# Expert weights of a two-layer block: one 1 MB transfer per chunk, or two of 512 KB

## The diff under test

Each chunk's load becomes two transfers of 512 KB, one for each half of 1024 columns. The first half is asked for when TensorE has used the first half of the place, the second when it has used the second. Each place has two semaphores, one for each half; the second one is a semaphore of an earlier stage, whose count at that point is added to what is waited for. ScalarE waits for each half by itself before it rounds that half. VectorE still takes a whole chunk after both high halves.

```diff
-        weights_in_e = [sem(f"expert_weights_in_{r}") for r in range(RING_E)]
+        weights_in_e = [(sem(f"expert_weights_in_{r}"), second) for r, second in
+                        enumerate((s_x, s_ctx, s_cols, S["gla_in"], S["kst_ready"], S["v_ready"]))]
+        landed_before = [(0, n) for n in (16, 16, 32, 2, len(GLA), 2 * (NTX + NTC))]
...
-            def load_weights(c, e):
-                sp.dma_start(ring_e[c % RING_E], io["we_stream"][bass.ds(e, 1), c, :, :].rearrange("a p n -> (a p) n")) \
-                    .then_inc(weights_in_e[c % RING_E], 16)
+            def load_weights(c, e, used):
+
+                for half in range(2):
+                    sp.wait_ge(weights_used_e, used + half)
+                    at = slice(half * KF, (half + 1) * KF)
+                    sp.dma_start(ring_e[c % RING_E][:, at],
+                                 io["we_stream"][bass.ds(e, 1), c, :, at].rearrange("a p n -> (a p) n")) \
+                        .then_inc(weights_in_e[c % RING_E][half], 16)
...
             for c in range(RING_E):
-                sp.dma_start(ring_e[c % RING_E], io["we_stream"][0, c]).then_inc(weights_in_e[c % RING_E], 16)
+                for half in range(2):
+                    at = slice(half * KF, (half + 1) * KF)
+                    sp.dma_start(ring_e[c % RING_E][:, at], io["we_stream"][0, c, :, at]) \
+                        .then_inc(weights_in_e[c % RING_E][half], 16)
...
-                    sp.wait_ge(weights_used_e, i * 2 * CHUNKS_E + (2 * c + 3))
-                    load_weights(c, e)
+                    load_weights(c, e, i * 2 * CHUNKS_E + (2 * c + 2))
                 e = sp.value_load(plan[0:1, bass.ds(i + 2, 1)], min_val=0, max_val=NE - 1)
                 for c in range(RING_E):
-                    sp.wait_ge(weights_used_e, i * 2 * CHUNKS_E + (2 * (CHUNKS_E + c) + 3))
-                    load_weights(c, e)
+                    load_weights(c, e, i * 2 * CHUNKS_E + (2 * (CHUNKS_E + c) + 2))
...
             def expert_high(c, half, used, landed):
-                if half == 0:
-                    act.wait_ge(weights_in_e[c % RING_E], landed)
+                act.wait_ge(weights_in_e[c % RING_E][half], landed_before[c % RING_E][half] + landed)
                 act.wait_ge(weights_used_e, used)
                 at = slice(half * D, (half + 1) * D)
                 nc.scalar.activation(ehigh[c % HIGH_E][:, at], ring_e[c % RING_E][:, at], ACT.Copy) \
```

More of the change, by code:

```diff
@@ L1893, in _ @@
             for r in range(HIGH_E, RING_E):
-                act.wait_ge(weights_in_e[r], n_blocks * (16 * CHUNKS_E // RING_E) + 16)
+                for half in range(2):
+                    act.wait_ge(weights_in_e[r][half],
+                                n_blocks * (16 * CHUNKS_E // RING_E) + (landed_before[r][half] + 16))
             act.sem_inc(S["moe_stored"], 1)
```

## The computation

```python
x_blk = h_pad[buf_tok].reshape(n_blocks, MOE_BLOCK, d)      # blocks of 128 rows, d = 1024

def expert_block(args):
    xb, e = args
    return (jax.nn.silu(xb @ w_g[e]) * (xb @ w_u[e])) @ w_d[e]   # 1024 -> 1536 -> 1024

y_blk = lax.map(expert_block, (x_blk, block_e)).reshape(-1, d)
```

## The kernel as it stood

| what | value |
|---|---|
| time, median of 3 runs | 3026.57 us (3026.47 to 3030.25) |
| the profiled execution's own time | 3026.51 us |
| its span | 3024.7 us |
| TensorE (PE) busy | 2842.6 us, 94% |
| VectorE (DVE) busy | 1808.8 us, 60% |
| ScalarE (ACT) busy | 1420.7 us, 47% |
| loads of expert weights | 294 of 1024.0 KB |
| expert low parts on VectorE (L2453) | 291, 666.8 us, 2319 ns each |
| expert high parts on ScalarE (L1832) | 582, 596.5 us, 1058 ns each |

### One profiled run, no edit

One profiled execution on the slowest core, in us unless ns is written; L12 is line 12 of the kernel. 1 busy time (PEld: TensorE's weight loads), 2 busy tenths in 40 slices (PEclk: granted clock), 3 DMA queues, 4 the chain that ended last, 5 costly groups with the idle time before them and its releaser, 6 DMA issues.

```text
span 3024.7 us, 35824 instructions
## 1 busy us (share of the span) xinstructions
PE 2842.6 (94%) x12878; PEld 2221.6 (73%) x12878; DVE 1808.8 (60%) x1942; ACT 1420.7 (47%) x1857; POOL 313.3 (10%) x317
## 2 busy tenths in 40 slices
PE   7999999995899999999998689999999989899999
PEld 1547888875777777777776568888877767788887
DVE  3435664364788888888888864544332884354432
ACT  2322333233677787777776543333223457433321
POOL 1200100032001000010014500000012221000000
PEclk9999999996999999999999799999999999899999
DMA  6920642323799998998988542222222110022222
GB/s 236 330 91 28 266 152 84 122 75 143 285 379 363 361 381 350 378 366 360 380 355 328 63 91 96 86 98 98 98 93 70 63 50 29 29 98 98 98 98 70
DMA packets 92833, 546.93 MB, mean 181 GB/s; under 512 B 9472, under 2 KB 21136, under 8 KB 34416
## 3 DMA queue, kind: packets, MB, share of 16 engines
q1 hardware_dynamic: 82016, 486.70, 43.4%
q0 software_dynamic: 10416, 58.53, 5.5%
q10 hardware_dynamic: 288, 0.15, 0.0%
HBM read 516.51 MB, written 41.42 MB: 184 GB/s over the span
## 4 chain that ended last, share of the span: by engine, by line
PE 73%; DVE 11%; issue 5%; ACT 4%; DMA 3%; POOL 1%; SPq 1%; DVEq 0%; ACTq 0%; POOLq 0%
PE bank L408 41%; PE bank L346 6%; PE bank L1358 5%; PE bank L1362 4%; PE bank L1361 4%; DVE expert_low L2453 3%; DMA arena<-in_we_stream 2%; ACT expert_high L1832 1%; PE bank L1342 1%; PE bank L1623 1%; DVE expert_x_low L2538 1%; DVE arena L2555 1%; PE bank L1550 1%; PE bank L1631 1%; DVE arena L2582 1%
## 5 line engine op out<-in xcount | busy, mean ns | idle before, releaser
L2453 DVE TENSOR_TENSOR expert_low<-arena,expert_high 128x2048 fp32r<-128x2048 f32 x291 | 666.8, 2319 | 109.3 <-ACT expert_high L1832 92.4
L1832 ACT ACTIVATE expert_high<-arena 128x1024 fp32r<-128x1024 f32 x582 | 596.5, 1058 | 202.8 <-PE bank L1358 108.5
L835 DVE TENSOR_TENSOR weight_parts<-ring_pages,weight_parts 128x1024 fp32r<-128x1024 f32 x185 | 227.1, 1228 | 463.5 <-ACT weight_parts L827 462.5
L827 ACT ACTIVATE weight_parts<-ring_pages 128x1024 fp32r<-128x1024 f32 x185 | 196.2, 1061 | 410.8 <-PE bank L408 398.2
L408 PE MATMUL bank<-high_b,weight_parts 128*128 128x512 f32 x1168 | 372.2, 400 | 8.7 <-DVE weight_parts L835 6.5
L1358 PE MATMUL bank<-expert_high,expert_x_low 128*128 128x512 f32 x768 | 307.2, 400 | 7.0 <-DVE expert_low L2453 3.5
L1361 PE MATMUL bank<-expert_high,expert_x_high 128*128 128x512 f32 x768 | 300.5, 391 | 0.0
L1362 PE MATMUL bank<-expert_low,expert_x_high 128*128 128x512 f32 x768 | 300.4, 391 | 0.0
L408 PEld LDWEIGHTS bank<-high_b,weight_parts 128*128 128x128 f32 x1168 | 220.1, 190 | 68.8 <-issue 20.9
L408 PE MATMUL bank<-low_b,weight_parts 128*128 128x512 f32 x584 | 229.6, 393 | 0.0
L408 PE MATMUL bank<-high_g,weight_parts 128*128 128x512 f32 x608 | 217.8, 393 | 1.8 <-DVE low_g L2705 1.8
(11 more groups left out here) (505 smaller groups left out, 4525.3 us busy)
## 6 DMA issues: line engine op xcount, KB each, us to landing
arena<-in_we_stream SPq DMA_DIRECT2D x294, 1024.0 KB, 6.6
ring_pages<-in_wb_stream SPq DMA_DIRECT2D x93, 1024.0 KB, 4.8
ring_pages<-in_wa_stream SPq DMA_DIRECT2D x49, 1024.0 KB, 4.9
arena<-in_mod POOLq DMA_DIRECT2D x16, 1024.0 KB, 5.4
xbuf<-arena POOLq DMA_DIRECT2D x25, 512.0 KB, 15.9
arena<-xbuf SPq DMA_DIRECT2D x17, 512.0 KB, 7.3
ybuf<-arena SPq DMA_DIRECT2D x16, 512.0 KB, 2.6
arena<-kd SPq DMA_DIRECT2D x16, 256.0 KB, 17.4
```

The source lines that it names most:

```text
L827: nc.scalar.activation(high, src, ACT.Copy).then_inc(weights_high, 1)
L835: nc.vector.tensor_tensor(low, src, high.bitcast(F32), ALU.subtract).then_inc(weights_split, 1)
L1832: nc.scalar.activation(ehigh[c % HIGH_E][:, at], ring_e[c % RING_E][:, at], ACT.Copy) \
L2453: nc.vector.tensor_tensor(elow[c % RING_E][:], ring_e[c % RING_E], ehigh[c % HIGH_E][:].bitcast(F32), ALU.subtract).then_inc(weights_split ...
```

## Forecast, written ahead of the run

TensorE was taken to set the pace in the expert loop, its idle time roughly 29 us in all. Of up to 1.06 us x 16 = 17 us, 13 were taken off the time, giving 3014 us, between 3007 and 3026.

## On the chip

New time over old: 1.0053, so slower.

| | before | after |
|---|---|---|
| time, median of 6 runs each | 3026.52 us (3021.18 to 3030.25) | 3042.29 us (3038.84 to 3050.81) |
| ratio, 95% interval | | 1.0053 (1.0041 to 1.0065) |
| profiled execution, its span | 3026.51 us, 3024.7 us | 3042.14 us, 3040.3 us |
| loads of expert weights, median us to landing | 294 of 1024 KB, 6.6 | 588 of 512 KB, 7.9 |
| first to last row store of the loop (15 blocks) | 815.99 us | 827.74 us |

The kernel became slower, by 0.53%. Each ratio here is taken over the fast runs of both kernels, so it needn't be the quotient of the two medians beside it. A transfer half as large takes longer from its request to its landing (7.9 us against 6.6).

A forecast was written before the change was run, and what follows sets the result against it.

The forecast's parts named there:

- The step that failed: At chunks 6 and 7: the last half was to land about when the whole chunk did, taking one rounding off VectorE's path.
- early rounding: ScalarE rounds a chunk's first half while the second lands: about 1.0 of 2.01 us saved, up to 1.06 us a block.
- The sum: TensorE's waits for chunks 6 and 7, 0.54 and 0.52 us: up to 1.06 us x 16 = 17 us, 13 forecast.
- the cost of more requests: In SyncE's queue: twice as many issues at 0.47 us each push back chunk 7's second half, lowering the forecast gain.
- the way to a slower time: Half-size rows at 10% more per byte: a block grows some 2 to 4 us, ending near 3070 us; slower had chance 0.10.

## Afterwards

### Why the prediction was wrong

**The main cause.** At the end of each of 16 blocks SyncE waits 4.4 us for the block's output row before it stores it and asks for more weights, and the transfer queue empties (from 2 to 3 us after this row store the DMA engines are busy 0.12 of the time). The first two chunks asked for after this stand, numbers 6 and 7 of the next block, are the ones TensorE is about to wait for. As four transfers of 512 KB they land later than as two of 1 MB: counted from the row store, chunk 6 is complete at 8.10 us instead of 7.03, chunk 7 at 10.91 instead of 9.52 and chunk 8 at 15.05 instead of 13.28 (means of 15 blocks). In the 7 us that begin 3 us after the row store the DMA engines moved 313 instead of 368 GB/s. TensorE gets a new wait in front of chunk 8, 0.56 us a block in the mean where it was 0. Two runs that are each other's complement show where the loss arises: with halves for chunks 6 and 7 alone the kernel took 3043.59 us, 1.0053 (1.0033 to 1.0072) of the time before, as much as the whole change; with halves for all chunks but these two it took 3032.11 us, 1.0017 (1.0004 to 1.0029).

**The step that failed.** The prediction said that the last half of a chunk should land about when the whole chunk did, so that early rounding is nearly pure gain. It landed 1.07 us later for chunk 6 and 1.39 us later for chunk 7, and early rounding, 1.0 us, does not quite make up for that: TensorE's waits before these two chunks are 0.78 and 0.56 us a block instead of 0.65 and 0.51, where the prediction had them all but vanish, and the one before chunk 8 comes on top. In the block compared, rounding of chunk 7's second half begins 10.67 us after the row store, where that of the whole chunk began at 9.48; it ends 0.24 us later than before in spite of the early start. The sum took the rate of a transfer to be the same at any size. It nearly is in a full queue (413 against 422 GB/s), and isn't just after an empty one, which is where the gain was to be made.

**Right: what early rounding is worth.** The prediction put it at up to 1.06 us a block. When the changed kernel was made to wait for both halves before it rounded the first, its loop grew by 17.08 us over 15 blocks, 1.14 us each (0.95 us without the two blocks in which the granted clock also fell), and its time to 3058.57 us. The halves cost 28.83 us in the loop and early rounding gives 17.08 back; the difference, 11.75 us, is what the loop lost. This was measured where the halves land late; what it would be worth with halves that land on time, no run shows.

**Too small: the cost of more requests.** The prediction kept back 4 of the 17 us for all later requests and for other work of VectorE. By its own 0.47 us for a request, two more of them ahead of chunk 7's second half are 0.94 us a block, 15 us in all. In the block looked at two requests in a row took 0.94 us, four took 2.10 us, and in the mean chunk 7's second half was asked for 4.14 us after the row store, where the whole chunk was at 2.82. Even so the requests are not what made it late. The first half after the stand landed 3.97 us after its request; at that the half asked for at 4.14 us could have landed at 8.11 (an estimate), and it landed at 10.91. The transfers were slow, not the requests for them.

**Right in direction, wrong in size: the way to a slower time.** The prediction named the shorter rows as the risk, at 10% more per byte all along the stream, ending near 3070 us. In a full queue they cost 2 to 3% (409 to 413 against 422 GB/s), and with rows of 4 KB in one transfer of 1 MB, without gaps between them in memory, the kernel took 1.0011 (0.9999 to 1.0022) of the time before. There is slack for that: at 409 GB/s the 18 MB of a block would take 46 us (an estimate) of the block's 54.4. What counted was not the mean price of a byte but how late the first chunks after the stand land. There the rows do have a share, by the gaps between them.

**What stays open.** Why the halves are slow after the stand. With the halves stored apart in memory, so that no gaps of 4 KB lie between the rows read, the loop took 820.42 us instead of 827.74 and the kernel 3037.05 us: the gaps are the larger part of the loop's loss. They delay the first half of chunk 6 (it landed at 5.65 us instead of 6.34), but the 7 us after the stand moved 313 GB/s in the mean with gaps and without, and chunk 7 still landed at 10.73 us. One transfer of 1 MB in the same layout moved 360 GB/s there. That points to the number of transfers as the other part, by a mechanism that no run shows. In that layout, one transfer rounded when whole and two rounded early left the loop at nearly the same length, 820.04 and 820.42 us, so the split gained nothing there either. Of the 15.8 us between the medians the loop explains 11.75; in the profiled pair nearly all of the rest lies ahead of the loop, where the code is the same and the granted clock over 45 us was 0.77 instead of 0.89, means of stretches at 2.4 and 1.2 GHz.

The Trainium skill, page "DMA: Bandwidth & Descriptors", section "Rules for kernel authors", asks for 128 partitions and at least 1 MiB per DMA where bandwidth is wanted. This case agrees where the queue starts empty (313 GB/s in halves against 368 in whole chunks), and hardly where it is full (413 against 422).

### What to carry to other kernels

Before a transfer is split so that its first part can be used early, look at what the queue does just before it: in a queue that is kept full, halves cost 2 to 3% of the rate here, and behind a stand of the issuing engine they came so late that the early start was lost and the next chunk was late as well. Keep the first transfers after a stand whole. Splitting only the others won nothing here either (1.0017 of the time before), and taking the stand away was not tried. If a load must be split, store its parts so that each is one run in memory: that gave back 7.3 of the 11.75 us. A split can be right in its own arithmetic (about 1 us a block, as forecast) and still lose by what it does to the transfers behind it, so put a price on the landing of the last part, not only of the first.

### What the runs showed of the hardware

- Loads split by partitions, 64 and 64, moved 222 GB/s with a full queue, where loads over 128 partitions moved 422, and the kernel took 16% longer. The Trainium skill, page "SBUF — State Buffer", section "Can I just issue two DMAs to hit both halves?", states just this: all 16 ports are reached only by one transfer that spans all 128 partitions, and two transfers to the two halves run one behind the other. The trace agrees: 222 GB/s is 0.53 of 422.
- DMA engines that the profile shows busy needn't move bytes at their usual rate: in the 7 us that begin 3 us after a block's row store they were busy 0.90 to 0.95 of the time in the mean of 15 blocks, and moved 313 GB/s where chunks 6 and 7 came as halves and 358 to 368 where they came whole.
